# A stage's second weight slot gets its own buffers, is split early, and is interleaved with the first slot over half of the tokens

### Which function is being tuned?

```python
# first block, D_FF = 2816
x = x + 0.5 * rmsnorm(swiglu(rmsnorm(x, g1), w_ffn1_in, w_ffn1_out), g2)
x = x +       rmsnorm(mixer (rmsnorm(x, g3), w_mix_in, ..., w_mix_out), g4)
x = x + 0.5 * rmsnorm(swiglu(rmsnorm(x, g5), w_ffn2_in, w_ffn2_out), g6)
# second block: adaptive norm, attention and pooling branches, then a norm
mod = silu(c) @ w_ada + b_ada
```

### Which lines change?

- Two new buffers, `xh` and `xl` (128x2048 floats each), hold the split weights of the second slot of each passage: slot 16 (`v`) and slot 32. They lie in the bytes of `sh` and `sl` of the feed-forward phase, which are those of `kS`, `cgS`, `ql`, `ct` and part of `sgo` in the mixer phase.
- ACT and DVE split the second slot ahead of the first (`hi_ahead`, `lo_ahead`), near the end of the stage before, and no longer in the middle or at the end of `carry_over`.
- PE takes the second slot in halves too. Over half 0 it does two chunks of the second slot after every two chunks of the first. The second slot's half 1 comes after the first slot's half 1.
- `half_sums` now comes after the second pair of chunks, and `half_spread` after the first slot's sixth chunk (before: after its fifth in the first passage, after its eighth in the second).
- `V_STEPS` keeps the same steps, at other chunks. `ada` 0 and 1 now come ahead of `spread`.
- The writers of the shared bytes wait: DVE's `kS` and POOL's memset of `ql` now wait until PE has finished slot 16.

```diff
-V_STEPS = {1: [("sums",)], 2: [("spread",), ("ada", 0), ("ada", 1)], 3: [("ada", 2), ("ada", 3), ("ada", 4), ("ada", 5)]}
+V_STEPS = {1: [("sums",)], 3: [("ada", 0), ("ada", 1), ("spread",)], 4: [("ada", 2), ("ada", 3)], 5: [("ada", 4), ("ada", 5)]}
...
+                xh = sb("xh", [P, SLOT], f32r, where=inner)
+                xl = sb("xl", [P, SLOT], f32r, where=inner)
...
+        AHEAD = {S_MIX + 1: 1, S_F2I + 1: 2}
+        def weights(n):
+            return (xh, xl) if n in AHEAD else (wh[n % 2], wl[n % 2])
...  # POOL
-            pool.wait_ge(slot_used, S_MIX)
+            pool.wait_ge(slot_used, S_MIX + 2)
             nc.gpsimd.memset(ql[:].bitcast(fp32), 0.0)
...  # ACT
+            def hi_ahead(n):
+                act.wait_ge(raw_full[n % 2], landed[n])
+                nc.scalar.activation(xh[:], raw[n % 2][:], ACT.Copy).then_inc(ahead_hi, 1)
...  # ACT, carry_over
                 high(0, 2)
-                hi(last + 2)
                 high(0, 3)
...  # ACT, end of ffn
                 first()
+                if not f:
+                    act.wait_ge(ada_step, 8)
+                    hi_ahead(S_MIX + 1)
                 hi(base_out + 11)
...  # ACT, mixer
                 if kind == "spread":
+                    hi(S_MIX + 2)
                     root(2)
-                    hi(S_MIX + 2)
...  # ACT, last out-slots of the mixer
             load_root(1)
+            hi_ahead(S_F2I + 1)
             hi(S_MO + 4)
...  # DVE
+            def lo_ahead(n):
+                dve.wait_ge(ahead_hi, AHEAD[n])
+                nc.vector.tensor_tensor(xl[:], raw[n % 2][:], xh[:].bitcast(fp32), ALU.subtract)
...  # DVE, carry_over
                 half_variance(stage, 5, 1)
-                if early:
-                    lo(last + 2)
                 normed(1, 0)
...
                 if early:
                     next_squares(0, 0)
                     next_squares(0, 1)
-                else:
-                    lo(last + 2)
...  # DVE, end of ffn
+                if not f:
+                    lo_ahead(S_MIX + 1)
                 lo(base_out + 11)
...  # DVE, mixer
                 if what == "qk":
...
+                    if n == 0:
+                        dve.wait_ge(slot_used, S_MIX + 2)
                     nc.vector.tensor_tensor(kS[:], ps[:, b + 1, :], rstd[:], ALU.mult)
...  # DVE, last out-slots of the mixer
             lo(S_MO + 3)
+            lo_ahead(S_F2I + 1)
             lo(S_MO + 4)
...  # PE, second passage (pair_halves)
+                    pe.wait_ge(lo_done, base_in + 2)
+                    for j in range(KD):
+                        pe.wait_ge(a_ready, READY[pre] + j + 1)
+                        half_slot(base_in, 0, j, 6)
+                        if j == 5:
+                            half_spread(3, 5, 1)
+                        if j % 2:
+                            if j == 1:
+                                pe.wait_ge(ev_done, 8 * 1 + 8)
+                                pe.wait_ge(hid_ready, PLAIN[0])
+                            for u in (j - 1, j):
+                                half_slot(base_in + 1, 0, u, 2)
+                        if j == 3:
+                            half_sums(3, 5, 1)
+                    for j in range(KD):
+                        pe.wait_ge(a_ready, READY[pre] + 8 + j + 1)
+                        half_slot(base_in, 1, j, 6)
+                    for j in range(KD):
+                        norm(j)
+                        half_slot(base_in + 1, 1, j, 2)
...  # PE, first passage
-            pe.wait_ge(lo_done, S_MIX + 1)
+            pe.wait_ge(lo_done, S_MIX + 2)
             for h in range(2):
                 for j, k in enumerate(ORDER):
                     pe.wait_ge(a_ready, READY[1] + 8 * h + j + 1)
                     half_slot(S_MIX, h, j, 6)
...
+                    if h == 0 and j == 5:
+                        half_spread(1, 5, 1)
+                    if h == 0 and j % 2:
+                        if j == 1:
+                            pe.wait_ge(ev_done, 8)
+                        for u in (j - 1, j):
+                            half_slot(S_MIX + 1, 0, u, 2)
                     if h == 0 and j == 3:
                         half_sums(1, 5, 1)
-                    elif h == 0 and j == 4:
-                        half_spread(1, 5, 1)
...
+            for j in range(KD):
+                for step in V_STEPS.get(j, ()):
+                    mixer_step(*step)
+                half_slot(S_MIX + 1, 1, j, 2)
```

More of the change, by code:

```diff
@@ L200, in program @@
                 ada_raw = sb("ada_raw", [P, 2, KD // 2, ADA], where=inner)
+            with ExitStack() as inner:
+                xh = sb("xh", [P, SLOT], f32r, where=inner)
+                xl = sb("xl", [P, SLOT], f32r, where=inner)
             sh = sb("sh", [P, 3, KD // 2, T // 2], f32r, where=phase)
@@ L309, in program @@
         rhi_done, rlo_done = sem("rhi_done"), sem("rlo_done")
+        ahead_hi = sem("ahead_hi")
         h7_done = sem("h7_done")
@@ L753, in hi @@
                     act.wait_ge(slot_used, i * 2 + (n - 1))
-                nc.scalar.activation(wh[n % 2][:], raw[n % 2][:], ACT.Copy).then_inc(hi_done, 1)
+                nc.scalar.activation(wh[n % 2][:], raw[n % 2][:], ACT.Copy).then_inc(hi_done, 2 if n + 1 in AHEAD else 1)
+            def hi_ahead(n):
+                act.wait_ge(raw_full[n % 2], landed[n])
+                nc.scalar.activation(xh[:], raw[n % 2][:], ACT.Copy).then_inc(ahead_hi, 1)
             def squares(stage, ready, banks=False):
@@ L1351, in lo @@
                 dve.wait_ge(hi_done, i * 2 + (n + 1))
-                nc.vector.tensor_tensor(wl[n % 2][:], raw[n % 2][:], wh[n % 2][:].bitcast(fp32), ALU.subtract).then_inc(lo_done, 1)
+                nc.vector.tensor_tensor(wl[n % 2][:], raw[n % 2][:], wh[n % 2][:].bitcast(fp32), ALU.subtract).then_inc(lo_done, 2 if n + 1 in AHEAD else 1)
+            def lo_ahead(n):
+                dve.wait_ge(ahead_hi, AHEAD[n])
+                nc.vector.tensor_tensor(xl[:], raw[n % 2][:], xh[:].bitcast(fp32), ALU.subtract)
             def inverse(stage, bank):
@@ L2310, in half_slot @@
                 k = ORDER[j]
+                high, low = weights(n)
                 for c in range(2):
                     at = slice(k * CB + c * P, k * CB + (c + 1) * P)
-                    last = three(ps[:, banks + c, COLS[h]], (wh[n % 2][:, at], wl[n % 2][:, at]),
+                    last = three(ps[:, banks + c, COLS[h]], (high[:, at], low[:, at]),
                                  (ah[:, k, COLS[h]], al[:, k, COLS[h]]), j == 0, j == KD - 1)
@@ L2395, in pair_halves @@
                     pe.wait_ge(ev_done, 8 * 1 + 5)
-                    pe.wait_ge(lo_done, base_in + 1)
-                    for h in range(2):
-                        for j in range(KD):
-                            pe.wait_ge(a_ready, READY[pre] + 8 * h + j + 1)
-                            half_slot(base_in, h, j, 6)
-                            if h == 0 and j == 3:
-                                pe.wait_ge(ev_done, 8 * 1 + 6)
-                                half_sums(3, 5, 1)
-                        if h == 0:
-                            half_spread(3, 5, 1)
-                            pe.wait_ge(ev_done, 8 * 1 + 8)
-                            pe.wait_ge(hid_ready, PLAIN[0])
-                            pe.wait_ge(lo_done, base_in + 2)
-                        for j in range(KD):
-                            if h:
-                                norm(j)
-                            half_slot(base_in + 1, h, j, 2)
+                    pe.wait_ge(lo_done, base_in + 2)
[3 more added lines that the diff above has]
+                        if j == 5:
+                            half_spread(3, 5, 1)
+                        if j % 2:
[12 more added lines that the diff above has]
+                        half_slot(base_in + 1, 1, j, 2)
                 if f:
@@ L2547, in _ @@
                     last = three(ps[:, 4, COLS[h]], (gh[:, k, :], gl[:, k, :]), (ah[:, k, COLS[h]], al[:, k, COLS[h]]), j == 0, j == KD - 1)
+                    if h == 0 and j == 5:
[5 more added lines that the diff above has]
+                            half_slot(S_MIX + 1, 0, u, 2)
                     if h == 0 and j == 3:
                         half_sums(1, 5, 1)
-                    elif h == 0 and j == 4:
-                        half_spread(1, 5, 1)
             last.then_inc(gate_mm, 1)
-            pe.wait_ge(ev_done, 8)
-            for n, (p, what, during) in list(enumerate(MIXER))[1:]:
-                if n >= 2:
+            for j in range(KD):
+                for step in V_STEPS.get(j, ()):
+                    mixer_step(*step)
+                half_slot(S_MIX + 1, 1, j, 2)
+            for n, (p, what, during) in list(enumerate(MIXER))[2:]:
+                if n >= 3:
                     pe.wait_ge(*evacuated[MIXER[n - 2][:2]])
@@ L2560, in steps @@
                 def steps(k):
-                    for step in (during if n > 1 else V_STEPS).get(k, ()):
```

(1 more changed line is left out.)

### What did one profiled run look like?

How to read it: one execution, slowest core, us unless ns; L and a number is a source line. 1 busy time by engine, 2 the same in 40 slices (tenths; PEclk the granted TensorE clock), 3 DMA queues, 4 the chain that set the end, 5 groups by cost and what they waited for, 6 DMA issues and landing times.

```text
span 1547.7 us, 22818 instructions
## 1 busy us (share of the span) xinstructions
PE 1518.8 (98%) x8825; PEld 1332.5 (86%) x8825; DVE 1012.1 (65%) x1195; ACT 713.2 (46%) x1036; POOL 63.0 (4%) x107
## 2 busy tenths in 40 slices
PE   8999999999999999999999998999999999999998
PEld 6899998888888889899999887788888888888887
DVE  3888885766776647888886235678888765432243
ACT  5554444236565326544444224566666633312134
POOL 4000000002100002000000001000000000000001
PEclk9999999999999999999999999999999999999999
DMA  5333326751322322233333232222222132332321
GB/s 167 109 102 102 97 82 233 253 166 55 113 82 64 101 93 71 82 105 98 98 108 123 95 103 60 55 82 55 61 75 81 55 109 82 109 108 82 108 82 55
DMA packets 134909, 153.23 MB, mean 99 GB/s; under 512 B 3600, under 2 KB 123532, under 8 KB 134844
## 3 DMA queue, kind: packets, MB, share of 16 engines
q1 hardware_dynamic: 131676, 137.40, 28.0%
q0 software_dynamic: 3024, 14.88, 2.8%
q10 hardware_dynamic: 144, 0.04, 0.0%
HBM read 150.08 MB, written 2.23 MB: 98 GB/s over the span
## 4 chain that ended last, share of the span: by engine, by line
PE 92%; DVE 3%; ACT 2%; POOL 1%; issue 1%; DMA 0%; DVEq 0%; SPq 0%; POOLq 0%; ACTq 0%
PE ps L2204 20%; PE ps L2206 20%; PE ps L2205 20%; PE ps L2374 16%; PE ps L2379 8%; PE ps L2628 1%; PE ps L2528 1%; DVE al L1447 1%; PE ps L2638 1%; PE ps L2611 1%; PE ps L2637 1%; PE ps L2610 1%; POOL acc L670 1%; DVE tt L1435 0%; PE ps L2288 0%
## 5 line engine op out<-in xcount | busy, mean ns | idle before, releaser
L2204 PE MATMUL ps<-ah,wh 128*128 128x512 f32 (+1 forms) x1376 | 528.8, 384 | 9.9 <-DVE al L1447 5.8
L2206 PE MATMUL ps<-ah,wl 128*128 128x512 f32 (+1 forms) x1376 | 516.8, 376 | 0.0
L2205 PE MATMUL ps<-al,wh 128*128 128x512 f32 (+1 forms) x1376 | 516.1, 375 | 0.0
L2204 PEld LDWEIGHTS ps<-ah,wh 128*128 128x128 f32 x1376 | 260.1, 189 | 56.4 <-DVE al L1447 7.3
L2206 PEld LDWEIGHTS ps<-ah,wl 128*128 128x128 f32 x1376 | 259.3, 188 | 47.7
L2205 PEld LDWEIGHTS ps<-al,wh 128*128 128x128 f32 x1376 | 259.9, 189 | 42.4
L1352 DVE TENSOR_TENSOR wl<-raw,wh 128x2048 fp32r<-128x2048 f32 x55 | 126.0, 2290 | 187.2 <-ACT wh L754 186.8
L754 ACT ACTIVATE wh<-raw 128x2048 fp32r<-128x2048 f32 x56 | 107.0, 1911 | 214.9 <-PE ps L2206 211.3
L2374 PE MATMUL ps<-al,wh 128*128 128x256 f32 x576 | 141.3, 283 | 0.0
L2374 PE MATMUL ps<-ah,wh 128*128 128x256 f32 x576 | 141.3, 283 | 0.0
L2374 PEld LDWEIGHTS ps<-al,wh 128*128 128x128 f32 x576 | 110.6, 192 | 0.1
(11 more groups left out here) (383 smaller groups left out, 2307.1 us busy)
## 6 DMA issues: line engine op xcount, KB each, us to landing
raw<-in_w_ffn_in SPq DMA_DIRECT2D x74, 512.0 KB, 3.5
raw<-in_w_ffn_out SPq DMA_DIRECT2D x22, 1024.0 KB, 4.9
raw<-in_w_in SPq DMA_DIRECT2D x36, 512.0 KB, 5.2
raw<-in_w_in SPq DMA_DIRECT2D x14, 1024.0 KB, 5.7
ada_raw<-in_w_ada POOLq DMA_DIRECT2D x8, 1536.0 KB, 7.0
raw<-in_w_mix_in SPq DMA_DIRECT2D x10, 1024.0 KB, 5.1
raw<-in_w_ffn_in SPq DMA_DIRECT2D x7, 1024.0 KB, 5.4
raw<-in_w_mix_out SPq DMA_DIRECT2D x4, 1024.0 KB, 5.0
```

The costliest lines, as they stand in the source:

```text
L2204: nc.tensor.matmul(bank, w[0], m[0], start=start, stop=False, skip_group_check=shared)
L2205: nc.tensor.matmul(bank, w[0], m[1], start=False, stop=False, skip_group_check=shared)
L2206: return nc.tensor.matmul(bank, w[1], m[0], start=False, stop=stop, skip_group_check=shared)
```

### What were the times without the change?

| | us |
|---|---|
| median of 3 runs | 1550.21 |
| the three runs | 1548.8, 1550.21, 1550.26 |
| the profiled execution | 1549.34 |
| its span in the profile | 1547.7 |
| PE busy in the span | 1518.8 (98%) |
| DVE busy | 1012.1 (65%) |
| ACT busy | 713.2 (46%) |
| POOL busy | 63.0 (4%) |

### What was expected?

The prediction took PE, busy 98% of the span, as the bound; +7.4 (first passage), +0.7 (second) and +1.7 (slow clock) made +9.8 us, giving 1559.1 or 1560.0, stated as 1559.5 us, range 1554.5 to 1563.

### Faster or slower?

The edit cost 0.52% of the run time.

| | before | after |
|---|---|---|
| median of the runs, us | 1550.21 | 1558.57 |
| range of the runs, us | 1548.8 to 1550.26 | 1557.55 to 1559.22 |
| profiled execution, us | 1549.34 | 1557.55 |
| its span, us | 1547.7 | 1555.9 |

The change makes the kernel slower: the ratio is 1.0052, with a 95% interval of 1.0039 to 1.0064.

What follows compares the result with a forecast made beforehand.

Steps and rivals of the forecast that it cites:

- Prices: PE matmuls: 0.1225 us at 256 columns, 0.2285 at 512; slot 16 as 96 halves instead of 48 wholes costs 0.8 us.
- The early split costs nothing: Splitting the second slot ahead of the first, near the end of the stage before, was costed at nothing.
- First passage: First spread 3.4 us late, kS held until slot 16 ends, S (first query-key product) late: +7.4 us.
- first gap: PE, done with slot 16 at 410.0, stands about 4.2 us until DVE's modulation is done.
- late factor: The spread factor that DVE reads into rstd in slot 16's second half: at 402.9 instead of 398.38.
- second gap: PE, after 24 matmuls of slot 17, stands 4.8 us ahead of S for the last low part.
- Second passage: Its spread comes at 608.75 instead of 608.13, DVE's chain sets the end: +0.7 us, from -1.0 to +1.5.
- The clock: PE at half clock after the new gaps, uncovered only after the one ahead of S: +1.7 us, from 0 to +3.3.
- the rival of the waits without the slow clock: Both new PE gaps come but no slow clock costs time: +7.4 + 0.7, 1558 us; chance 0.20.
- The sum: +7.4 + 0.7 + 1.7 = +9.8 us: 1559.1 from the profiled execution, 1560.0 from the median; stated 1559.5.

Runs made afterwards that it cites:

- split_only: Against the kernel before: early split kept, xh and xl laid 10,480 bytes higher, PE's matmul order as before; 1551.17 us, ratio 1.0003.
- moved_up: The change with xh and xl laid 10,480 bytes higher, so that kS and ql need no wait for slot 16; 1555.47 us.
- filled: moved_up with 18 matmuls on constants, their result unread, in PE's gap ahead of S; 1554.34 us.
- first_only: The change in the first passage only, the second passage as in the kernel before; 1557.06 us, ratio 1.0046.

### Why the prediction came out as it did

- **Prices.** Right. PE ran 48 more matmuls (8873 for 8825); slot 16 ended at 409.8 (predicted 410.0).
- **The early split costs nothing.** Right for the first passage, where split_only shows it alone. In the second a slow stretch covers the comparison.
- **First passage.** Right within 0.2 us at each of these marks: first pair 372.14 (372.05), sums 377.28 (377.2), spread 381.21 (381.2), `rstd` 402.83 (402.9), `kS` 410.04 (410.1), first gap 4.14 (4.2), S 424.45 (424.6). The term was +7.4 and measured +7.1. The runs divide it into 3.7 for the wait behind slot 16 and 3.4 for the late factor. The prediction's own marks hold the same division, though it does not spell it out: it had DVE at `kS` by 406.4 without the wait and at 410.1 with it, which is 3.7. Its second gap, 4.8 us, measured 2.02; the step on the clock below says why.
- **Second passage.** Right in mechanism and sign, +0.5 for +0.7: the spread is 0.5 us late, and the next sums with it.
- **The clock.** This step failed. The prediction had a gap of 4.8 us ahead of S, and behind it a slow stretch that costs 1.7 us. It said that the first slow stretch might shorten the second gap to some 2.5 us and that this would still be above 2.03. It was shortened to 2.02, and the clock stayed at 1.00. The term measured 0.2 at most (7.36 us from S to `vT`, for 7.19). In this the rival of the waits without the slow clock, 1558, to which I gave 0.20, is nearer to what happened, though not in its reason: a slow stretch did follow the first gap, and only its cost was hidden.
- **The size of that term, where it exists,** was right: an uncovered slow stretch costs 2.1 us (moved_up against filled), inside the 1.8 to 3.3 of the prediction. What was wrong is the reading that the length of a gap says whether a slow stretch follows.
- **The sum.** 7.1 + 0.5 + 0.2 is 7.8. The forecast's terms add up to 9.8, so they were 2.0 too high, 1.5 of it the clock. The profiled executions differ by 8.2, the medians by 8.4. Some 0.2 of the rest is the start (362.47 for 362.32); the rest stays unassigned. That unassigned part, and the choice of 1559.5 between the two sums 1559.1 and 1560.0, brought the forecast to within 0.9 us. This is luck, and no sign that the clock's term was there.

### What carries over to other kernels?

A buffer that is laid into bytes of a later phase ties the first writer of that phase to the buffer's last reader; count what is queued behind that writer on its engine, not the writer. When work is interleaved into an engine's gaps, ask of each small step that it passes (sums, a spread) who waits for it: in the second passage the interleaving with an early spread was worth 0.9 us, and the late spread cost 1.4. And when a wait is taken away, follow the next queue before building it: low parts, copy, exponent and table load each became the wait in turn, and only with all four in order was the kernel measurably faster.

### What did the hardware show that was not expected?

- **The length of a gap did not decide the clock.** Behind 1.63 us PE ran slow for a while (split_only); behind 1.63 and 1.66 at the same place it did not (first_only; before); behind 2.02 it did not (after), behind 2.03 it did (before, at the start). The longer gaps named here (2.73, 3.44, 3.58, 4.14, 4.21, 4.64, 4.83 and 6.30 us) each had a slow stretch behind them.
- **A slow stretch that ends in a wait is free.** In the change PE ran slot 17 at 1.2 GHz, and lost no more than it would have waited for `ql`: the second gap was 2.02 us instead of the 4.8 that the same matmuls at 0.2285 us each would have left (an estimate from the earlier trace rows).
